# The first four matmul groups on a norm's output, chunk by chunk over four PSUM banks

### What is the reference?

```python
def rmsnorm(x, g):
    xf = x.astype(jnp.float32)
    xf = xf * lax.rsqrt(jnp.mean(xf * xf, axis=-1, keepdims=True) + EPS)
    return (xf * g.astype(jnp.float32)).astype(x.dtype)
...
def modulate(h, shift, scale):
    return h * (1 + scale[:, None, :]) + shift[:, None, :]
...
def conv_module(h, ctx, w_pw1, b_pw1, w_dw, b_dw, ln_g, ln_b, w_pw2, b_pw2):
    a = h @ w_pw1 + b_pw1                                   # (B, T, 2D)
    z = a[..., :D_MODEL] * jax.nn.sigmoid(a[..., D_MODEL:])  # GLU -> (B, T, D)
...
def swiglu(h, w_gate, w_up, w_down):
    return (jax.nn.silu(h @ w_gate) * (h @ w_up)) @ w_down
...
    for i in range(DEPTH):
...
        h = modulate(rmsnorm(x, norm_mix_g[i]), sh1, sc1)
...
        x = x + g1[:, None, :] * out
        h = modulate(rmsnorm(x, norm_ffn_g[i]), sh2, sc2)
        x = x + g2[:, None, :] * swiglu(h, ffn_w_gate[i], ffn_w_up[i], ffn_w_down[i])
    return rmsnorm(x, final_norm_g), jnp.stack(conv_new), jnp.stack(gmlp_v)
```

### Which lines change?

In each tile of the first projection, and in each tile of the first unit of the feed-forward in either layer, four banks are taken at once, and a new step (zk, gk) does the first four groups together: for each of the eight chunks it waits for that chunk alone and then issues one matmul into each of the four banks. TensorE's part of the old steps is left out for these groups; the other engines' parts stay as they were. The remaining groups go as before.

```diff
     def ffn_tile(l, u, t, hid, place, tick, mid=None, last=False):
         n = UNIT_CHUNKS[u]
+        if u == 0:
+            b = [bank() for _ in range(4)]
+            emit(('gk', l, t, b))
         for hc in range(n):
-            emit(('gu', l, u, t, hc, bank(), bank(), hid, place))
+            b1, b2 = b[2 * hc:2 * hc + 2] if u == 0 and hc < 2 else (bank(), bank())
+            emit(('gu', l, u, t, hc, b1, b2, hid, place))
             tick()
...
     def z_tile(t):
+        b = [bank() for _ in range(4)]
+        emit(('zk', t, b))
         for j in range(KC):
-            emit(('z', t, j, bank(), bank()))
+            if j < 2:
+                emit(('z', t, j, b[2 * j], b[2 * j + 1]))
+            else:
+                emit(('z', t, j, bank(), bank()))
             yield
...
-            elif k == 'z':
+            elif k == 'zk':
+                _, t, b = st
+                H = norm_out(('c', t))
+                w = W['pw1', 0]
+                pe.wait_ge(*weights(('pw1', 0)))
+                fill(b[0], [ACT.at('z', t, 0)])
+                fill(b[1], [DVE.at('z', t, 0)])
+                fill(b[2], [ACT.at('z', t, 1)])
+                fill(b[3], [DVE.at('z', t, 1)])
+                for kc in range(KC):
+                    pe.wait_ge(*ACT.at('nfin', ('c', t), kc))
+                    for i in range(4):
+                        o = (256, 0, 384, 128)[i]
+                        ins = pe.engine.matmul(PS[:, b[i], :], lhsT=w[:, kc, o:o + 128], rhs=H[:, kc, :],
+                                               start=(kc == 0), stop=(kc == KC - 1))
+                        if kc == KC - 1:
+                            ins.then_inc(*PE.did('z' if i % 2 else 'zg', t, i // 2))
+            elif k == 'z' and st[2] > 1:
...
-            elif k == 'gu':
+            elif k == 'gk':
+                _, l, t, b = st
+                H = hf(l, t)
+                pe.wait_ge(*weights(('g', l, 0)))
+                pe.wait_ge(*weights(('u', l, 0)))
+                for hc in range(2):
+                    fill(b[2 * hc], [ACT.at('sg', l, 0, t, hc)])
+                    fill(b[2 * hc + 1], [DVE.at('hid', l, 0, t, hc)])
+                for kc in range(KC):
+                    pe.wait_ge(*ACT.at('nfin', ('f' if l == 0 else 'h', t), kc))
+                    for i in range(4):
+                        o = i // 2 * 128
+                        ins = pe.engine.matmul(PS[:, b[i], :], lhsT=W['gu'[i % 2], l, 0][:, kc, o:o + 128], rhs=H[:, kc, :],
+                                               start=(kc == 0), stop=(kc == KC - 1))
+                        if kc == KC - 1:
+                            ins.then_inc(*PE.did('gu'[i % 2], l, 0, t, i // 2))
+            elif k == 'gu' and (st[2] > 0 or st[4] > 1):
```

### Where does the old version spend its time?

One profiled execution on the slowest core, in us unless ns is written; L12 is line 12 of the kernel. 1 busy time (PEld: TensorE's weight loads), 2 busy tenths in 40 slices (PEclk: granted clock), 3 DMA queues, 4 the chain that ended last, 5 costly groups with the idle time before them and its releaser, 6 DMA issues.

```text
span 1875.9 us, 27268 instructions; the slowest of 8 cores (1854.1 to 1875.9 us)
## 1 busy us (share of the span) xinstructions
PE 1672.6 (89%) x10184; PEld 815.1 (43%) x10184; DVE 910.1 (49%) x1570; ACT 593.2 (32%) x864; POOL 69.8 (4%) x118
## 2 busy tenths in 40 slices
PE   1777988858999999999889899988899999999996
PEld 1335545423444444444344443434334444444443
DVE  1355574654444355343556555654443343453445
ACT  2445554755311111115233333435451111111143
POOL 1110000000000000000000000000000000000000
PEclk9999989979999999999989999999999999999999
DMA  9972479053343336250506730434320301140013
GB/s 178 211 191 49 86 165 218 13 157 96 59 75 59 66 47 118 51 90 1 109 16 133 180 130 23 145 71 158 99 46 1 68 2 34 38 84 15 1 58 124
DMA packets 41893, 162.34 MB, mean 87 GB/s; under 512 B 3328, under 2 KB 15360, under 8 KB 27778
## 3 DMA queue, kind: packets, MB, share of 16 engines
q0 software_dynamic: 17568, 112.87, 29.7%
q1 hardware_dynamic: 24196, 47.73, 7.7%
HBM read 214.07 MB, written 27.72 MB: 129 GB/s over the span
## 4 chain that ended last, share of the span: by engine, by line
PE 71%; DVE 9%; ACT 8%; DMA 7%; issue 5%; DVEq 0%; ACTq 0%; POOL 0%; SPq 0%; POOLq 0%
PE PS L809 71%; DMA Wada<-w_ada 2%; DMA scr_z<-ZT 1%; DVE ST L1554 1%; DMA scr_b<-BBR 1%; DMA Wgo<-scr_wo 1%; ACT L1064 1%; DVE X L1316 1%; DVE VNB L1313 1%; DVE TMh L1316 1%; DVE X L1308 1%; DVE SG L1313 1%; DVE TMf L1316 1%; ACT V L1237 1%; DVE ST L1316 1%
## 5 line engine op out<-in xcount | busy, mean ns | idle before, releaser
L1216 ACT ACTIVATE SGT<-PS 128x512 f32<-128x512 f32 x176 | 104.7, 596 | 687.7 <-PE PS L809 643.3
L1308 DVE TENSOR_TENSOR HID<-SGT,PS 128x512 bf16<-128x512 f32 x176 | 120.7, 687 | 411.7 <-PE PS L809 384.8
L809 PE MATMUL PS<-HID,Wd 128*128 128x512 bf16 (+1 forms) x1440 | 313.7, 374 | 2.9 <-DVE HID L1308 1.7
L1316 DVE SCALAR_TENSOR_TENSOR X<-PS,MOD,X 128x512 f32<-128x512 f32 (+1 forms) x392 | 262.9, 733 | 106.3 <-PE PS L809 106.3
L809 PEld LDWEIGHTS PS<-HID,Wd 128*128 128x128 bf16 x1440 | 139.3, 98 | 166.1 <-issue 8.3
L809 PE MATMUL PS<-Hf,Wg 128*128 128x512 bf16 x704 | 173.1, 390 | 26.2 <-ACT Hf L1120 23.7
L809 PE MATMUL PS<-Hf,Wu 128*128 128x512 bf16 x704 | 168.6, 383 | 0.0
L809 PE MATMUL PS<-Hh,Wg 128*128 128x512 bf16 x704 | 168.3, 382 | 0.0
L809 PE MATMUL PS<-Hh,Wu 128*128 128x512 bf16 x704 | 166.9, 380 | 0.0
L809 PE MATMUL PS<-Hc,Wpw 128*128 128x512 bf16 x512 | 121.6, 398 | 23.9 <-ACT Hc L1120 17.7
L809 PE MATMUL PS<-UM,Wgo 128*128 128x512 bf16 x512 | 122.2, 402 | 15.1 <-DVE UM L1308 4.2
(11 more groups left out here) (206 smaller groups left out, 1561.0 us busy)
## 6 DMA issues: line engine op xcount, KB each, us to landing
Wada<-w_ada POOLq DMA_DIRECT2D x24, 1024.0 KB, 12.0
Wgu<-scr_wu POOLq DMA_DIRECT2D x12, 1024.0 KB, 5.3
Wgo<-scr_wo POOLq DMA_DIRECT2D x12, 1024.0 KB, 5.2
Wg<-w_gate POOLq DMA_DIRECT2D x10, 1024.0 KB, 12.2
Wu<-w_up POOLq DMA_DIRECT2D x10, 1024.0 KB, 12.7
Wd<-w_down POOLq DMA_DIRECT2D x10, 1024.0 KB, 13.2
X<-xp SPq DMA_DIRECT2D x8, 1024.0 KB, 17.6
Wpw<-w_pw POOLq DMA_DIRECT2D x6, 1024.0 KB, 18.1
```

Source lines behind the costliest of these rows:

```text
L809: ins = pe.engine.matmul(out, lhsT=a, rhs=m, start=(start and i == 0), stop=(stop and i == n - 1))
L1216: a.activation(out=SGT[place][hc % 2], in_=PS[:, b1, :], func=AF.Silu).then_inc(*ACT.did('sg', l, u, t, hc))
L1308: return v.tensor_tensor(out=out, in0=in0, in1=in1, op=op)
L1316: return v.scalar_tensor_tensor(out=out, in0=in0, scalar=s, in1=in1, op0=op0, op1=op1)
```

### How fast was the old version?

| what | value |
|---|---|
| time, median of 3 runs | 1902.85 us (1878.43 to 2067.87) |
| the profiled execution's own time | 1877.4 us |
| its span on the slowest core | 1875.9 us (the cores: 1854.1 to 1875.9) |
| TensorE busy | 1672.6 us, 89% |
| VectorE busy | 910.1 us, 49% |
| ScalarE busy | 593.2 us, 32% |
| granted TensorE clock, mean of the slowest core | 0.959 |
| chain that ended last | TensorE 71%, VectorE 9%, ScalarE 8%, DMA 7%, issue 5% |

### What happened to the run time?

About level: a run takes 0.19% more time than it did.

The changed kernel took 1881.73 us (median of 13 runs), the kernel before 1878.75 us (13 runs on the same chips). The ratio is 1.0019 with a 95% interval of 1.0011 to 1.0027: slower by 0.19%, about 3.6 us, where 18 us less had been forecast. All ratios here leave out runs in which one group of four cores was held at a lower clock; the medians count them.

A forecast was written before the change was run, and what follows sets the result against it. TensorE was taken as the bounding engine where the change acts; 23 us of shortened waits less some 5 us for weights and memory round trips, about 18 us from 1877.4, gave 1860 us, range 1843 to 1888.

The forecast's parts named there:

- 23 us of shortened waits: TensorE's waits for a norm's last chunk, projection and layer 0's feed-forward: sum of savings 23 us, all on TensorE's path.
- 5 us that transfers would take back: Near these tiles: weights and round trips through memory should take back some 5 us of the saving.
- 7 us were forecast: Layer 0's feed-forward tile 1, wait 16.39 us: 32 matmuls end just after the last chunk instead of 8 us after; 7 us.
- the tiles without a wait to lose: Layer 1's four tiles, with no listed wait for Hh, can gain nothing; no loss entered the sum for tiles without waits.
- the way to the other side: First readers get banks after 32 matmuls instead of 16, 4.2 us later; on seven tiles 29 us added, about 1884 us.
- the prediction's rival: Seven tiles without a wait: late first readers add 29 us against 23, about 1884 us; no separate chance given.
- Projection tile 0, 5 us forecast: First projection tile 0: TensorE starts near 42.7 instead of 48.49 and follows the chunks; four groups end about 5 us sooner.
- Projection tile 1, 6 us forecast: First projection tile 1 waits 9.99 us; chunks at tile 0's rate cover some 6 us of it.
- part of 5 us forecast for two tiles: The other two waits, 7.3 us together, of which tile 3's is 2.72 us, give perhaps 5 us.

### Why was the prediction wrong?

The forecast was 1860 us, from 23 us of shortened waits less 5 us that transfers would take back; the kernel came out 0.19% slower than before. **The main cause is that the first four groups of every tile were moved, also on tiles where TensorE did not wait for the norm, and three of these lost more than two of the waiting tiles gained: 12.5 us against 8.8 us by the stages of the trace.** With only the four tiles changed that waited in the middle of the run (projection tile 1, layer 0's tiles 1 to 3), the kernel took 1866.64 us against 1877.83 us before (ratio 0.9947); with only the eight others changed it took 1891.28 us (1.0074). The product of the two, 1.0021, is close to the whole change's 1.0019. With only the three losing tiles changed it took 1896.13 us (1.0085), so they carry the loss of the eight. Even without them 10 us were gained where 18 had been forecast.

In the rows below L860 and L950 are the new loops of the projection and of the feed-forward, L818 every other group of the changed kernel and L809 every group of the kernel before; L1138 (before: L1096) is the square of a norm, L1185 ScalarE's part of SG.

**What was right.** On layer 0's feed-forward tile 1 TensorE had stood still for 16.39 us until the last chunk; 7 us were forecast, and the trace shows 7.6 us when only the waiting tiles are changed, and 5.6 us in the full change. Tile 3 gives 3.2 us. A chunk-by-chunk tile does follow the norm, and where TensorE had the full clock the order itself cost nothing: on projection tile 2 the 32 matmuls took 7.07 us chunk by chunk and 7.07 us group by group.

**The step that failed: the tiles without a wait to lose were counted as free.** The prediction said of layer 1's four tiles only that they can gain nothing. It named the harm to tiles without a wait as the way to the other side, but put 29 us on seven tiles and one mechanism, the first reader that gets its bank 4.2 us later, and left all of it out of the sum. That its 1884 us for that case, and the range up to 1888 us, fit the measured 1881.73 us is luck: three tiles paid, not seven, 12.5 us and not 29, against a gain of 8.8 us and not 23. They paid for three reasons:

- *Four banks wanted at once (layer 1's tile 1, 4.7 us).* The kernel before asks for one bank per group, and had no wait here. The new loop needs all four emptied before its first chunk is through, and VectorE empties the last tile's banks in pairs between the steps of the next norm. TensorE waits 2.83 us for the fourth, on all eight cores. Then it runs at the low clock. With the four groups one after the other, but the four banks still waited for together, the wait is 2.83 us and the loss 4.7 us again: the order of the matmuls is not the cause. No run claims the banks without also moving groups forward; that the claim is the cause is read from the wait, which ends with VectorE's X, the reader of those banks.
- *Work moved out of a gap (projection tile 2, 4.6 us).* Two groups that used to run while ScalarE squared the next norm's input (3.69 us) now run ahead of it. Nothing is left for TensorE in that time, and its wait for VectorE's U grows from 2.47 us to 5.86 us. That wait comes after the square because VectorE takes its instructions in order: U stands behind SG, and ScalarE's part of SG behind the square. The following 18 matmuls take 4.00 us instead of 2.14 us. With the groups in whole-bank order at the same place 3.5 us of this are left. That the place in the order is the cause is read from the timeline, where the 32 matmuls wait for no bank; no run moved the groups back alone.
- *A late first reader (layer 0's tile 0, 3.2 us).* ScalarE and VectorE get their first bank after 32 matmuls instead of 16; HID comes late (a wait of 1.55 us), then the layer norm's steps behind it, then the next norm's square (4.58 us instead of 2.71 us). With the same tiles changed but the groups one after the other this loss is 0.0 us. Of the three it is the only one that the prediction's rival describes.

The profile of the changed kernel at layer 1's tile 1, first the timeline, then three windows (us; busy us and count of TensorE, weight loads, VectorE, ScalarE, GpSimd; granted clock; DMA):

```profile
1400.88 0.38 PE L950 MATMUL PS<-Hh,Wg 128*128 128x512 bf16 x1 [2.83 <-DVE X L1358]
```

In the kernel before, the same tile's first group follows without a wait, on the same core:

```profile
1382.54 1.89 PE L809 MATMUL PS<-Hh,Wg 128*128 128x512 bf16 x8
```

```profile
1393.00:1401.00 8.00, 4.98 (x23) 2.02 (x22) 6.16 (x10) 2.89 (x4) 0.00 (x0) 1.00 0.00 0
1401.00:1405.00 4.00, 4.00 (x12) 1.47 (x11) 3.08 (x6) 1.44 (x2) 0.00 (x0) 0.57 0.01 4
1405.00:1409.00 4.00, 4.00 (x20) 1.79 (x19) 1.36 (x3) 0.72 (x1) 0.00 (x0) 1.00 0.00 0
```

The granted clock is 0.57 of full speed in the 4 us after the wait, that is mostly the lower level of 1.2 GHz, and 12 matmuls fall into them against 20 in the next 4 us. From the first start to the last end the tile's 64 matmuls take 15.66 us, 13.98 us in the kernel before (core 1 of both traces): 1.7 us of clock on top of a wait of 2.83 us make nearly all of the 4.7 us.

The timeline of the changed kernel at projection tile 2:

```profile
152.32 7.07 PE L860 MATMUL PS<-Hc,Wpw 128*128 128x512 bf16 x32
...
166.17 3.69 ACT L1138 ACTIVATE Hc<-X 128x2048 bf16<-128x2048 f32 x2
...
169.77 0.67 ACT L1185 ACTIVATE SG<-PS,HB 128x512 f32<-128x512 f32 x1
...
173.30 4.00 PE L818 MATMUL PS<-ZR,U 128*128 128x256 bf16 x18 [5.86 <-DVE U L1350]
```

and of the kernel before, where 16 matmuls of the tile run beside the square, up to the same group of 18:

```profile
159.03 3.62 PE L809 MATMUL PS<-Hc,Wpw 128*128 128x512 bf16 x16
...
160.33 3.69 ACT L1096 ACTIVATE Hc<-X 128x2048 bf16<-128x2048 f32 x2
...
167.53 2.14 PE L809 MATMUL PS<-ZR,U 128*128 128x256 bf16 x18 [2.47 <-DVE U L1308]
```

The tile's second SG had been released by TensorE at the end of the 32 matmuls, at about 159.4 us, and runs at 169.77, behind the square, though ScalarE stood idle for 1.67 us before 164.70. The Trainium skill (PSUM — Partial Sum Buffer, Engine vs sequencer instructions) says that the queues of ScalarE and VectorE are strictly first in, first out and that matmuls start in program order. The trace agrees: SG ran some 10 us after its release, in its place in the order, and TensorE ran nothing else in the 5.86 us.

**Terms that were too large.** The prediction took all 23 us of its sum to lie on TensorE's path and set 5 us against transfers. Three more removed waits were not worth what the sum had for them, and transfers took back the 11 us of the first two:

- Projection tile 0, 5 us forecast: none. The forecast let TensorE start near 42.7 us, but the first piece of the weights landed at 45.55 us, and it started at 45.90, 2.6 us sooner than before. Then it waited 3.98 us for the third piece, which had landed in time for the later start. The tile's last read came 2.7 us later than before, 0.6 to 1.1 us later in the runs that left the tile as it was.
- Projection tile 1, 6 us forecast: 0. It started 6.7 us sooner, but the next matmuls wait for VectorE's SG in either kernel; changed together with layer 0's tiles 1 to 3, its stage moved by 0.4 us, the wrong way. SG stands in VectorE's order behind a sum for the single new tokens (YS), that one behind GpSimd's product, and the product starts when the transfer of their context (CTXF) lands. In each of the eight kernels, on every core, these matmuls start 11.15 to 11.26 us after that sum, however early TensorE was done. The changed kernel's rows:

```profile
119.36 7.67 POOL L1722 TENSOR_TENSOR CTXF<-CTXF,PP 128x3840 f32<-128x3840 f32 x1 [33.12 <-DMA CTXF<-scT]
...
127.13 4.15 DVE L1482 TENSOR_REDUCE YS<-CTXF 128x128 f32<-128x3840 f32 x1 [8.24 <-POOL CTXF L1722]
```

- Layer 0's tile 2, part of 5 us forecast for two tiles: 0.0. The wait of 4.6 us for its last chunk turned into a longer wait, 5.17 us instead of 0.19 us, for the square of the next norm in the middle of the same tile. On core 1, the kernel before:

```profile
456.64 3.57 PE L809 MATMUL PS<-Hf,Wg 128*128 128x512 bf16 x8 [4.61 <-ACT Hf L1120]
...
466.04 1.89 PE L809 MATMUL PS<-Hf,ONESB 128*128 128x512 bf16 x8 [0.19 <-ACT Hf L1096]
```

and the changed one:

```profile
468.24 3.57 PE L818 MATMUL PS<-Hf,ONESB 128*128 128x512 bf16 x8 [5.17 <-ACT Hf L1138]
```

So the two tiles that paid give 8.8 us in the full change, 10.7 us where only the four waiting tiles are changed, where 23 us were put down, and nothing was put down for 12.5 us of new losses. What stays open is why the runs with only layer 0's tiles 1 and 3 changed were scattered (ratio 0.995 to 1.0025), though their trace has the full 10.7 us, and why the eight other tiles taken group by group were not timed faster than chunk by chunk (ratios 1.0072 and 1.0074), though by the stages some 3 us should have gone.

### What carries over to other kernels?

Go chunk by chunk only on the tiles whose row in the trace has a wait for the last chunk, and ask of each what TensorE would meet next: here a late transfer, another engine's chain and the next norm's square each took a shortened wait back whole. On a tile without such a wait the same order has a price: it wants four banks emptied together, takes filler work away from a later gap, and gives the first reader its bank late. When a gain is missing, run the change on the tiles that should gain and on the rest by themselves; two ratios that multiply to that of the whole tell more than any sum.

### What did the runs show of the hardware that was not expected?

- Matmuls that go round four PSUM banks run as fast as eight in a row into one: 32 took 7.07 us on projection tile 2 in both orders, at a granted clock of 1.00.
- A short wait can cost its clock as well. Behind 2.83 us of waiting TensorE had 0.57 of its clock for the next 4 us, and behind a wait of 5.86 us the next 18 matmuls lasted 4.00 us, at a granted clock of 0.50, the lower of the two levels. Not every wait did this: behind 2.47 us, in the kernel before, the same 18 took 2.14 us at a granted clock of 1.00. The wait that the trace lists can thus be only part of the price: 2.83 us stood for 4.7 us.
